# A two-layer streaming encoder: both layers written out on TensorE, decayed queries computed earlier, and four smaller moves

**Trace summary.** How to read it: one execution, slowest core, us unless ns; L and a number is a source line. 1 busy time by engine, 2 the same in 40 slices (tenths; PEclk the granted TensorE clock), 3 DMA queues, 4 the chain that set the end, 5 groups by cost and what they waited for, 6 DMA issues and landing times.

```text
span 2458.7 us, 50000 instructions
## 1 busy us (share of the span) xinstructions
PE 2344.7 (95%) x17534; PEld 2274.2 (92%) x17534; DVE 1689.4 (69%) x2559; ACT 933.1 (38%) x1774; POOL 1439.8 (59%) x1589
## 2 busy tenths in 40 slices
PE   7999999999888999999999999999999889999997
PEld 7999999998777899999999999999887878999997
DVE  6777776554657877777568777666446668777775
ACT  3333324533336633333343333254233266333324
POOL 4666667644246766556747556767441667666564
PEclk9999999999999999999999999999999999999999
DMA  5222222122212132223212222222131221232221
GB/s 193 92 97 94 86 93 93 62 68 78 85 52 72 53 103 86 89 82 108 81 56 104 86 85 102 94 68 79 59 105 49 74 76 44 87 103 86 93 91 51
DMA packets 62652, 206.54 MB, mean 84 GB/s; under 512 B 7320, under 2 KB 14488, under 8 KB 61848
## 3 DMA queue, kind: packets, MB, share of 16 engines
q1 hardware_dynamic: 52288, 184.83, 22.6%
q10 hardware_dynamic: 10200, 19.59, 2.4%
HBM read 195.73 MB, written 7.88 MB: 83 GB/s over the span
## 4 chain that ended last, share of the span: by engine, by line
PE 84%; DVE 6%; issue 3%; POOL 2%; ACT 2%; ACTq 0%; DVEq 0%; POOLq 0%
PE pairD L506 21%; PE pairB L686 19%; PE pairA L686 14%; PE pairD L515 8%; PE pairA L506 7%; PE pairB L506 4%; PE pairA L515 2%; PE pairB L515 2%; POOL w L2566 1%; POOL scratch L2626 1%; DVE y L2045 1%; PE pairB L1147 1%; DVE y L2073 1%; PE pairB L1001 0%; DVE h_lo L2181 0%
## 5 line engine op out<-in xcount | busy, mean ns | idle before, releaser
L2583 POOL TENSOR_TENSOR w<-w_raw,w 128x256 fp32r<-128x256 f32 x360 | 320.0, 914 | 305.3 <-DVE w_0f L1897 271.5
L2566 POOL TENSOR_TENSOR w<-w_raw,w 128x256 fp32r<-128x256 f32 x556 | 481.0, 896 | 11.6
L2559 POOL TENSOR_SCALAR w<-w_raw 128x1024 fp32r<-128x1024 f32 x139 | 154.7, 1113 | 297.4 <-issue 256.5
L506 PE MATMUL pairD<-h_hi,w 128*128 128x288 f32 x1536 | 280.5, 299 | 18.4 <-DVE cs L2348 7.2
L506 PEld LDWEIGHTS pairD<-h_hi,w 128*128 128x128 f32 x1536 | 231.5, 191 | 21.9 <-DVE cs L2348 7.5
L686 PE MATMUL pairB<-tq,w 128*128 128x288 f32 x1728 | 247.4, 295 | 0.0
L1963 DVE TENSOR_TENSOR y<-y,pairD 128x576 f32<-128x576 f32 x256 | 192.1, 750 | 79.2 <-PE pairD L506 78.3
L686 PEld LDWEIGHTS pairB<-tq,w 128*128 128x128 f32 x1728 | 235.9, 188 | 0.0
L506 PE MATMUL pairD<-h_hi,d 128*128 128x288 f32 x1152 | 205.7, 295 | 1.2 <-DVE y L1963 1.2
L515 PE MATMUL pairD<-x_hi,w 128*128 128x288 f32 x832 | 175.0, 302 | 23.3 <-DVE w L1800 12.4
L2583 POOL TENSOR_TENSOR e<-w_raw,e 128x256 fp32r<-128x256 f32 x72 | 67.3, 956 | 214.9 <-ACT e L1269 214.9
(11 more groups left out here) (439 smaller groups left out, 6254.7 us busy)
## 6 DMA issues: line engine op xcount, KB each, us to landing
w_raw<-in_stream SPq DMA_DIRECT2D x348, 512.0 KB, 3.5
scratch<-pc ACTq DMA_DIRECT2D x32, 72.0 KB, 2.2
out_ak<-pa ACTq DMA_DIRECT2D x2, 1152.0 KB, 4.4
out_y<-y SPq DMA_DIRECT2D x8, 288.0 KB, 2.2
mem_raw<-in_mem ACTq DMA_DIRECT2D x2, 1024.0 KB, 4.8
cst<-in_consts ACTq DMA_DIRECT2D x1, 1804.0 KB, 9.4
tb_dram<-in_rel ACTq DMA_DIRECT2D x2, 768.0 KB
y<-in_x ACTq DMA_DIRECT2D x2, 576.0 KB, 7.1
```

What stands on the lines that cost most here:

```text
L506: ins.append(mm(out[0:m, half, 0:n], wt, mv_[:, c:c + n], start=(start and i == 0), stop=(stop and i == 2)))
L2559: pool.tensor_scalar(hi, w_raw[:, j], 1.0, 0.0, ALU.mult, ALU.add).then_inc(unit_hi, 1)
L2566: i_ = pool.tensor_tensor(lo[:, b], w_raw[:, j, b], hi[:, b].bitcast(F32), ALU.subtract)
L2583: i_ = pool.tensor_tensor(lo[:, c], src[:, c], hi[:, c].bitcast(F32), ALU.subtract)
```

**Starting point.**

- median of 3 runs: 2466.77 us (2464.84 to 2467.1)
- the profiled execution: 2460.5 us, span 2458.7 us
- busy PE (matmul): 2344.7 us, 95% of the span
- busy DVE, POOL, ACT: 1689.4, 1439.8, 933.1 us
- chain that ended last: PE 84%, DVE 6%, issue 3%, POOL 2%, ACT 2%
- granted TensorE clock: 0.989

**Task.**

```python
x = layer_norm(ALPHA * x + 0.5 * swiglu(x, ffn1...), g[0], b[0])      # D_FF = 2816
mix, state = parallel_mixer(x, ...)                                    # 4 head groups: band attention, retention,
x = layer_norm(ALPHA * x + mix, g[1], b[1])                            # mLSTM, RG-LRU
x = layer_norm(ALPHA * x + cross_attention(x, mem_k, mem_v, w_q, w_o), g[2], b[2])
x = layer_norm(ALPHA * x + 0.5 * swiglu(x, ffn2...), g[3], b[3])

# retention, per chunk: the earlier state is read through decayed queries
o = o + jnp.einsum('blhd,bhde->blhe', q, S0) * q_dec[None, :, :, None]
```

**Modification.** TensorE's program has both layers written out, not a loop over them; the second layer's first head takes up `stats` of the layer before at its middle. The heads behind norms 0 and 2 put their first two units of the first half into banks A and B, after a wait for all four scalings of that half; the other heads keep the order D, then A and B. The decayed queries `qw` are made in steps 8 and 9 of the band attention, not behind it. ScalarE squares the mean ahead of its table load, VectorE splits the last hidden tile's two operations around a scaling, and GpSimd splits the memory tokens three weight units later.

```diff
-            with pe.Fori(0, DEPTH) as l:
+            for l in range(DEPTH):
                 owed = 2
+                if l:
+                    for c in sem_list:
+                        c.n = 0
...
                     for h in range(2):
                         labels = [(*n, h) for n in names]
                         banks = ROT + [A.bank[h], B.bank[h]]
-                        between = (lambda: stats(before, 1)) if h == 0 and before is not None else None
+                        if h == 0 and before in (0, 2):
+                            banks = banks[4:] + banks[:4]
+                            pe.wait_ge(ln_scaled.sem, ln_scaled.value(l, 8 * before + 4))
+                        between = None
+                        if h == 0 and before is not None:
+                            between = lambda: stats(before, 1)
+                        elif h == 0 and l:
+                            between = lambda: stats_above()
                         two_as_ready(u, x_stage, banks, labels, h, between)
...
+                def stats_above():
+                    n = stats_done.n
+                    stats(3, 1, ("ffn", 1), l - 1)
+                    stats_done.n = n
...
-                stats(3, 1, ("ffn", 1))
+                if l == DEPTH - 1:
+                    stats(3, 1, ("ffn", 1))
...
 # ScalarE, norm_of_ffn
+                    mean_square(j, 0)
                     nc.scalar.preload_act_table_set("natural_log_exp_and_others")
-                    mean_square(j, 0)
                     rstd(j, 0)
...
 # VectorE, norm_of_ffn
-                    hidden_half(fi, FT - 1, 1)
+                    hidden_made(fi, FT - 1, 1)
                     scale(j, 0, 1)
+                    hidden_half_lo(FT - 1, 1)
...
 # VectorE, band attention steps: A_DECAY = (8, 9)
+                    if n in A_DECAY:
+                        p = A_DECAY.index(n)
+                        step(v.tensor_tensor(qw[:, p, 0:TP]..., pc[:, 2 + p, 0:TP]..., qdec[:, p:p + 1, :]..., ALU.mult))
+                        step(v.tensor_tensor(qw[:, p, TP:TOK], pc[:, 2 + p, TP:TOK], qdec[:, p, 0:TS], ALU.mult))
...
 # VectorE, behind add_down(("mix", 2), range(2, 4))
-                for p in range(2):
-                    step(v.tensor_tensor(qw[:, p, 0:TP]..., ALU.mult))
-                    step(v.tensor_tensor(qw[:, p, TP:TOK], ..., ALU.mult))
...
 # GpSimd
-                units(mix + HEAD, cross - 5)
+                units(mix + HEAD, cross - 2)
                 split_mem()
-                units(cross - 5, cross + 2)
+                units(cross - 2, cross + 2)
```

More of the change, by code:

```diff
@@ L124 @@
 A_STEPS = [(p, *x) for p in range(2) for x in [("t", t) for t in range(4)] + [("s", 0), ("s", 1)]]
-A_ROWS, A_PROJ, A_ROT, A_TURN = (2, 5), (1, 3, 7, 9, 11), (4, 6, 10, 12), (1, 2, 4, 5)
+A_ROWS, A_PROJ, A_ROT, A_TURN, A_DECAY = (2, 5), (1, 3, 7, 9, 11), (4, 6, 10, 12), (1, 2, 4, 5), (8, 9)
 COUNTS = {
@@ L283, in build_program @@
             cs = sb("cs", [P, 2, 6, P], scope=s)
+            beside_pr = sb("beside_pr", [P, 256], scope=s)
             qw = sb("qw", [P, 2, TOK], scope=s)
@@ L449, in _ @@
             pe.sem_inc(unit_done, UNITS - 2)
-            with pe.Fori(0, DEPTH) as l:
+            for l in range(DEPTH):
                 owed = 2
+                if l:
+                    for c in sem_list:
+                        c.n = 0
+                    for pair in (A, B, D0, D1):
+                        for b in (pair, *pair.bank):
+                            b.n = 0
                 def take(pair, label, at=0, index=None):
@@ L463, in fill, with read_done @@
                     ins.then_inc(pair.full.sem, 1)
-                def read_done(label):
+                def read_done(label, layer=None):
                     pair, n = uses[label]
-                    pe.wait_ge(pair.free.sem, pair.free.value(l, n + 1))
+                    pe.wait_ge(pair.free.sem, pair.free.value(l if layer is None else layer, n + 1))
                 def pairs_read(*pairs):
@@ L748, in ffn, with stats @@
                     tail(u0 + FFN_UNITS - TAIL, fi, j, h0, ("ffn", fi))
-                def stats(j, h, label=None):
+                def stats_above():
+                    n = stats_done.n
+                    stats(3, 1, ("ffn", 1), l - 1)
+                    stats_done.n = n
+                def stats(j, h, label=None, layer=None):
+                    layer = l if layer is None else layer
                     c = slice(h * HT, h * HT + HT)
@@ L760, in stats @@
                         for n in range(KT):
-                            read_done((label, h, n))
+                            read_done((label, h, n), layer)
                             i = mm(b.t[:, 0:HT], avg, y[:, n, c], start=(n == 0), stop=(n == KT - 1))
@@ L765, in stats @@
                         await_ev("y_summed", 2 * j + h + 1)
-                    pe.wait_ge(stats_ready.sem, stats_ready.value(l, 2 * j + h + 1))
+                    pe.wait_ge(stats_ready.sem, stats_ready.value(layer, 2 * j + h + 1))
                     for pair, src in ((B, s2),) if label else ((A, s1), (B, s2)):
@@ L2454, in _ @@
                         step(v.tensor_tensor(x_, x_, t_, ALU.add), E("b.turned"))
+                    if n in A_DECAY:
+                        p = A_DECAY.index(n)
+                        step(v.tensor_tensor(qw[:, p, 0:TP].rearrange("p (t n) -> p t n", t=4),
+                                             pc[:, 2 + p, 0:TP].rearrange("p (t n) -> p t n", t=4),
+                                             qdec[:, p:p + 1, :].to_broadcast([P, 4, P]), ALU.mult))
+                        step(v.tensor_tensor(qw[:, p, TP:TOK], pc[:, 2 + p, TP:TOK], qdec[:, p, 0:TS], ALU.mult))
                 full(("a.o", 1))
```

**Effect.** The kernel needs nearly the same time, 0.31% more.

| | before | after |
|---|---|---|
| median | 2465.81 us (2460.53 to 2469.92, 8 runs) | 2472.43 us (2469.28 to 2481.24, 8 runs) |
| ratio | | 1.0031, 95% interval 1.0016 to 1.0046 |
| the profiled execution | 2460.5 us | 2477.92 us |

The change made the kernel slower by 0.31%, where 2454.5 us was forecast. The two profiled executions lie near opposite ends of their ranges, so their difference of 17 us overstates that of the medians, 6.6 us. Within a stage the traces can still be laid side by side.

A forecast was written before the change was run, and what follows sets the result against it. The prediction took TensorE, busy 95% of the span, to bound the kernel. Its terms, 5 + 4.5 + 3.8 + 1 - 2, summed to a gain of 12 us, so 2454.5 us, range 2446 to 2463.

The forecast's parts named there:

- the second network's head: Start of the second network in each layer: a new wait was to lose 1.5 us per layer at most, 2 in all.
- The late start: At the second network's head: TensorE starts some 3 us later, half absorbed by its 1.5 us wait for GpSimd's last unit.
- Decayed queries: Between an add and the retention's states: net gain 2.2 us per layer, 4.5 in all, after 1 us back in steps 8 and 9.
- the later split of the memory tokens: GpSimd's later memory split: it lies in slack, so 0 gain.
- The layer boundary: From one layer's tail to the next head: writing the loop out saves about 5 us, once.
- The mixer's head: Start of the mixer: banks A and B and an earlier VectorE chain gain 1.9 us per layer, 3.8 in all.
- The last norm: End of the program: the earlier mean and hidden tile gain about 1 us.

**Why the prediction was wrong.**

**The main cause.** The kernel became slower because the new bank order was also given to the head of the second network. There the second half asks for banks D0.0 and D1.0, which now hold the first half's second gate and "up" product; VectorE reads the "up" product only behind 5.16 us of work on its token sums, at 854.85 us, and TensorE, done at about 847.9 us, stands still for 7.6 us in layer 0 and 8.05 us in layer 1. With that head alone put back the kernel took 2450.16 us, 22.3 us less than the changed kernel and 14.6 us less than before (ratio 0.9939); with that head alone changed in the kernel before it took 2488.29 us, 23.5 us more than before.

**The step that failed: the second network's head was reckoned to lose 1.5 us per layer at most, 2 in all, from its later start.** It lost 22.3 us. The prediction asked when the first half's banks are free to be taken, and did not ask when the second half gets its banks back. A head fills six banks twice over, so a turn of the order for the first half changes who must read before the second half may begin. With the late start kept and the banks in the old order the kernel took 2458.0 us; with the late start kept and the second half turned as well, 2457.13 us. By these medians the bank's return is 14 to 15 us of the loss and the late start the other 7 to 8. The traces of the head itself give the bank more: from the statistics of its first half to its first tile pair the head took 62.1 and 63.5 us in the two layers of the changed kernel, 52.5 to 54.0 in those two kernels, and 50.3 with that head put back, so 19 to 20 us for the bank and 4 to 6 for the late start. Either way the bank is most of it.

**The late start, by itself, was mis-sized too.** The mechanism was right: TensorE waits for a scaling (3.76 us, against 1.24 us before), and GpSimd's last unit (1.50 us before) then holds nothing up. But a wait of 0.6 to 1.2 us for GpSimd came back at the first tile pair, and in place of 1 us per layer 2.2 to 3.6 were measured in the traces of the head, and some 4 by the medians. The medians' size is the less certain: the ranges of 2448.97 to 2454.45 us (that head put back) and 2453.04 to 2461.69 us (late start kept) just overlap, and the two profiles also differ by 6.9 us in a stretch where their programs are the same.

**Decayed queries: right in kind, and too small.** 4.5 us in all were forecast, after a toll of 1 us per layer in the band attention. With that head put back there was no toll: the band attention's product behind both moved pairs starts at 693.43 us as before, since each pair of operations takes 0.69 and 0.22 us where VectorE has slack. And the gain was 5.2 us in layer 0 and 5.8 in layer 1. Some 3 us of it is TensorE's wait for the states, 3.57 us before and 0.60 after. The rest is the clock: in the 35 us from 700 on it was granted 0.90 before, behind that idle stretch, and 1.00 after. But this is the best case. Over the profiles of all six kernels the stretch from ahead of the band attention to the group norm took 123.7 us on average with the queries made late and 120.2 with them made early, so 3.5 us per layer. About 1.3 us per layer were lost again in the cross-attention with that head put back, where 16 matmuls behind a wait as long as before took 2.92 us in place of 2.00, at a granted clock of 0.62 in place of 1.00. The forecast put the later split of the memory tokens, which falls in that part, at 0; no run changes it alone.

**The layer boundary: the wait was not GpSimd's, and 2.3 us were gained in place of 5.** The profile of before put a wait of 3.23 us on a weight unit of GpSimd; the prediction took it for the turn of the hardware loop, and with the program written out the head started 7.5 us before that unit was done. That leaves the turn as the cause, but by exclusion only: what the head needs is there 0.87 us behind the tail in the new program, while the statistics moved into the head in the same step, and no row shows what TensorE did in the 3.23 us. The Trainium skill, "Runtime: NRT & Kernel Launch", section "Instruction fetch mechanics", says that a taken branch out of the fetched window makes the engine fetch its target first, and calls this one reason why kernels prefer unrolling. The trace agrees as far as it goes, with 3.23 us before and no such wait after. From the tail's start to the next network's first tile pair it is 86.1 us with that head put back, against 88.3 before; 0.9 of these 2.3 us lie in the tail itself and 1.4 behind it. What the prediction left out are the next limits: 0.87 us for an add that frees a bank, 1.60 us for the first half's bank at the second half (the same hand-back as in the main cause, in the old order and shorter), and 1.29 us for a weight unit at the first tile pair.

**The mixer's head: 3.8 us forecast, none found.** The waits of 0.63 us in the tail and 1.94 us at the head's start did go. But the statistics in the head's midst wait for GpSimd's sum of squares, 2.52 us in their place. From the start of the tail before it to the mixer's first output product it is 138.98 us with the second network's head put back, against 139.22 before, in layer 0, and 0.9 us longer in layer 1. The start was not what set the end.

**The last norm: about 1 us forecast, none found.** From the last tail's start to the end it is 56.30 us with that head put back, against 56.22 before. That the earlier mean and the split hidden tile gain nothing is read from these stretches; neither was run alone.

Without that head's term the forecast was a gain of 14.3 us, and 14.6 were measured with that head put back. That is luck: one term came out larger, one at under half its size, and two at nothing. In the two profiles the terms add up to some 10 us, as the spans do (2458.7 and 2448.1 us); the other 4 us of the medians are not assigned. The profiled execution of the kernel before was itself 4.3 us under its median.

**What to carry to other kernels.**

When a set of PSUM banks is filled several times in turn, don't only ask whether a bank is free at the first filling. For every bank that the next round asks for, look up which instruction reads it and what stands ahead of that instruction in its engine's queue: the bank asked for first must be the one whose reader comes first. A reorder that pays in one user of a helper should be reckoned anew for each of its users: here the readers in the mixer's head were not the ones in the second network's. And an earlier start gains only if nothing in the midst of the stage waits for the same chain.

**What the runs showed that was not expected.**

- An idle stretch of TensorE can cost more than its length. In the kernel before, behind 3.57 us without work, the stretch from 700 to 735 us had a mean granted clock of 0.90, and 2.24 us of the 5.19 that the earlier queries saved in layer 0 came after the wait; in the changed kernel, behind 7.62 us, the 35 us from 845 on had 0.85. Each mean mixes the clock's two levels, 1.2 and 2.4 GHz.
- The clock does not fall in the same places in every execution. Eight passes of one and the same program, from ahead of the band attention to the group norm, took 118.4 to 124.3 us, so a gain of a few us read from one pair of profiles is not yet a gain.
- The profile put the wait at the loop's turn on a semaphore that went up 0.08 us earlier (GpSimd's unit ended at 1232.74 us, the matmul began at 1232.82). It was a coincidence: with the loop gone the head did not wait for that unit at all.
